# Expert weights by quarters of the ring: four chunks to a transfer, and one product row for the down projection

## The diff under test

A ring slot's four neighbours become one quarter of 4 MB, loaded by one transfer with one semaphore. To have long contiguous runs, a partition takes four neighbouring rows of the weights: 32 KB in one run for gate/up, two runs of 16 KB for down. The rows of a chunk are then every fourth row, so the columns of `hrow` and `ac` are written in the matching order. A quarter is refilled when all its four chunks have been used. The last expert's four down chunks remain single transfers (8 KB runs), with a semaphore each. The ring's loads 12 to 15 go out in one transfer after `s_bt` 24. The four down products of an expert stand in one row between the gate/up chunks 3 and 4.

```diff
-    CHUNKS += ([("gate_up", b, k) for k in range(4)] + [("down", b - 1, k) for k in range(2)]
-               + [("gate_up", b, k) for k in range(4, 6)] + [("down", b - 1, k) for k in range(2, 4)]
-               + [("gate_up", b, k) for k in range(6, 8)])
+    CHUNKS += ([("gate_up", b, k) for k in range(4)] + [("down", b - 1, k) for k in range(4)]
+               + [("gate_up", b, k) for k in range(4, 8)])
...
+QUADS = RING // 4
+SINGLE = PLACE["down", NE - 1, 0]
...
-        m_w = [sem(f"m_w{k}") for k in range(RING)]
+        m_w = [sem(f"m_w{k}") for k in range(QUADS)]
+        m_single = [sem(f"m_single{k}") for k in range(1, 4)]
...
-                eng.wait_ge(m_w[i % RING], 16 * (i // RING + 1))
+                if i % 4 == 0:
+                    eng.wait_ge(m_w[i // 4 % QUADS], 16 * (i // RING + 1))
+                elif i > SINGLE:
+                    eng.wait_ge(m_single[i - SINGLE - 1], 16)
                 return ring[i % RING]
...
+        def by_rows(f, a):
+
+            return f.rearrange("p (i n a) -> p i n a", a=a, n=P), lambda f: f.rearrange("p (i a n) -> p i n a", a=a, n=P)
...
-            def load_chunk(kind, e, k, slot):
+            def load_quarter(kind, e, k, slot):
+                f, w = quarter[slot][:, :], expert(d["w_" + kind], e)
                 if kind == "gate_up":
-                    sp.dma_start(ring[slot][:, :], expert(d["w_gate_up"], e)[P * k:P * k + P, :]).then_inc(m_w[slot], 16)
+                    ins = sp.dma_start(f, w[4 * P * k:4 * P * k + 4 * P, :].rearrange("(p a) n -> p (a n)", a=4))
                 else:
-                    sp.dma_start(half_rows(ring[slot][:, :]), expert(d["w_down"], e)[2 * P * k:2 * P * k + 2 * P, :].rearrange(
-                        "(a p) n -> p a n", p=P)).then_inc(m_w[slot], 16)
+                    ins = sp.dma_start(half_rows(f), w.rearrange("(g p a) n -> p g (a n)", g=2, a=4))
+                ins.then_inc(m_w[slot], 16)
...
             def load_next(first, last):
-                for i in range(first, last):
+                for i in range(first, min(last, SINGLE), 4):
                     kind, b, k = CHUNKS[i]
                     if i >= RING:
-                        sp.wait_ge(m_use, i - RING + 1)
-                    load_chunk(kind, b, k, i % RING)
+                        sp.wait_ge(m_use, i - RING + 4)
+                    load_quarter(kind, b, k // 4, i // 4 % QUADS)
+                for i in range(SINGLE, last):
+                    sp.wait_ge(m_use, i - RING + 1)
+                    load_single(i)
...
-            sp.wait_ge(s_bt, 20)
-            load_next(12, 14)
             sp.wait_ge(s_bt, 24)
-            load_next(14, 16)
+            load_next(12, 16)
             load_next(RING, len(CHUNKS))
...
-                down(b - 1, range(0, 2))
+                down(b - 1)
                 gate_up(b, range(4, 6))
-                down(b - 1, range(2, 4))
                 gather(b + 1)
...
-                nc.scalar.activation(hrow[0:r, c, 512 * g:512 * g + 512], hbanks[n][0:r, :], ACT.Copy,
+                rows, turned = by_rows(hbanks[n][0:r, :], 4)
+                nc.scalar.activation(turned(hrow[0:r, c, 512 * g:512 * g + 512]), rows, ACT.Copy,
                                      scale=rs[0:r, c:c + 1]).then_inc(s_hrev, 1)
...
-                v.tensor_tensor(ac[:, :], lin[:, :], sg[:, :], ALU.mult).then_inc(m_act, 1)
+                a = 2 if isinstance(b, int) and b == NE - 1 else 4
+                rows, turned = by_rows(lin[:, :], a)
+                v.tensor_tensor(turned(ac[:, :]), rows, by_rows(sg[:, :], a)[0], ALU.mult).then_inc(m_act, 1)
```

More of the change, by code:

```diff
@@ L261, in build_layer @@
         sg, ac, acT, yb = [at(n, k0 + 4 * C_NEG + 2048 * i, [P, 512]) for i, n in enumerate(("sg", "ac", "acT", "yb"))]
-        ring = [at(f"ring{k}", (wreg + 65536 + 8192 * k, wreg + 32768 + 8192 * (k - 4), p0 + 8192 * (k - 8),
-                                wreg + 8192 * (k - 12))[k // 4], [P, 2 * D]) for k in range(RING)]
+        quarter = [at(f"quarter{k}", first, [P, 8 * D]) for k, first in enumerate((wreg + 65536, wreg + 32768, p0, wreg))]
+        ring = [quarter[k // 4][:, 2 * D * (k % 4):2 * D * (k % 4) + 2 * D] for k in range(RING)]
         B = [bank(i) for i in range(8)]
@@ L403, in arrived @@
                 i = PLACE[kind, b, k]
-                eng.wait_ge(m_w[i % RING], 16 * (i // RING + 1))
+                if i % 4 == 0:
+                    eng.wait_ge(m_w[i // 4 % QUADS], 16 * (i // RING + 1))
+                elif i > SINGLE:
+                    eng.wait_ge(m_single[i - SINGLE - 1], 16)
                 return ring[i % RING]
             i = k if kind == "gate_up" else KT + k
-            after(eng, m_w[i], 16, b, 16 * (NE * 12 // RING + 1 - NE))
+            if i % 4 == 0:
+                after(eng, m_w[i // 4], 16, b, 16 * (NE * 12 // RING + 1 - NE))
             return ring[i]
+        def by_rows(f, a):
+            return f.rearrange("p (i n a) -> p i n a", a=a, n=P), lambda f: f.rearrange("p (i a n) -> p i n a", a=a, n=P)
         def used(eng, kind, b):
@@ L550, in expert, with load_single @@
                 return table[0][bass.ds(e, 1)].rearrange("a n m -> (a n) m")
-            def load_chunk(kind, e, k, slot):
+            def load_quarter(kind, e, k, slot):
+                f, w = quarter[slot][:, :], expert(d["w_" + kind], e)
                 if kind == "gate_up":
-                    sp.dma_start(ring[slot][:, :], expert(d["w_gate_up"], e)[P * k:P * k + P, :]).then_inc(m_w[slot], 16)
+                    ins = sp.dma_start(f, w[4 * P * k:4 * P * k + 4 * P, :].rearrange("(p a) n -> p (a n)", a=4))
                 else:
-                    sp.dma_start(half_rows(ring[slot][:, :]), expert(d["w_down"], e)[2 * P * k:2 * P * k + 2 * P, :].rearrange(
-                        "(a p) n -> p a n", p=P)).then_inc(m_w[slot], 16)
+                    ins = sp.dma_start(half_rows(f), w.rearrange("(g p a) n -> p g (a n)", g=2, a=4))
+                ins.then_inc(m_w[slot], 16)
+            def load_single(i):
+                kind, e, k = CHUNKS[i]
+                done = m_single[i - SINGLE - 1] if i > SINGLE else m_w[i // 4 % QUADS]
+                sp.dma_start(ring[i % RING][:, :], d["w_down"][0][e][2 * P * k:2 * P * k + 2 * P, :].rearrange(
+                    "(p a) n -> p (a n)", a=2)).then_inc(done, 16)
             def load_bias(b, e):
@@ L592, in extra @@
                 after(sp, m_use, 12, b)
-                for k in range(KT):
-                    load_chunk("gate_up", e, k, k)
+                for k in range(2):
+                    load_quarter("gate_up", e, k, k)
                 load_bias(b, e)
-                for k in range(4):
-                    load_chunk("down", e, k, KT + k)
+                load_quarter("down", e, 0, 2)
             extra_blocks(sp, extra)
```

## The program it belongs to

```python
D_MODEL = 1024; D_FF = D_MODEL; N_EXPERTS = 32; TOP_K = 4

def expert_block(args):
    xb, e = args                                     # the rows of one expert, x 1024
    hb = (xb @ w_gate_up[e] + b_gate_up[e]).astype(f32)          # (1024, 2048) per expert
    glu = jnp.minimum(hb[:, :D_FF], SWIGLU_LIMIT)
    lin = jnp.clip(hb[:, D_FF:], -SWIGLU_LIMIT, SWIGLU_LIMIT)
    act = (glu * jax.nn.sigmoid(SWIGLU_ALPHA * glu) * (lin + 1.0)).astype(xb.dtype)
    return act @ w_down[e] + b_down[e]                           # (1024, 1024) per expert
...
out = jnp.zeros((T + 1, D), f32).at[rows_t].add(ys.reshape(R, D) * rows_w[:, None])
```

## Where the time went without the edit

| | |
|---|---|
| time, median of 3 (lowest to highest) | 1450.17 us (1449.85 to 1450.7) |
| the profiled execution, its own time | 1450.08 us |
| its span | 1448.3 us |
| PE busy | 1387.2 us, 96% |
| DVE, ACT, POOL busy | 507.5, 255.3, 108.1 us |
| moved by DMA | 481.20 MB, mean 332 GB/s |
| gate/up loads (256) / down loads (128) | 1024 KB each, 22.4 / 23.5 us from issue to landing |

### Profiler output for the unedited kernel

How to read it: one execution, slowest core, us unless ns; L and a number is a source line. 1 busy time by engine, 2 the same in 40 slices (tenths; PEclk the granted TensorE clock), 3 DMA queues, 4 the chain that set the end, 5 groups by cost and what they waited for, 6 DMA issues and landing times.

```text
span 1448.3 us, 18174 instructions
## 1 busy us (share of the span) xinstructions
PE 1387.2 (96%) x7559; PEld 666.8 (46%) x7559; DVE 507.5 (35%) x1097; ACT 255.3 (18%) x465; POOL 108.1 (7%) x107
## 2 busy tenths in 40 slices
PE   8999999999999999999999999999999999999996
PEld 6888985477887433333333322333223232233321
DVE  5655244314112238234224322342222432224323
ACT  3443341122101311111011101110011110111112
POOL 0002110100000010001001000010000100001000
PEclk9999899999999999999999999999999999999998
DMA  7532537645549799999999999999999999999995
GB/s 237 194 126 84 155 95 235 207 149 181 176 165 395 291 396 416 417 416 417 417 417 416 416 417 418 417 416 416 417 417 417 417 417 416 419 417 416 416 416 203
DMA packets 131314, 481.20 MB, mean 332 GB/s; under 512 B 17599, under 2 KB 38511, under 8 KB 98035
## 3 DMA queue, kind: packets, MB, share of 16 engines
q1 hardware_dynamic: 130180, 478.61, 83.9%
q10 hardware_dynamic: 954, 1.07, 0.3%
q0 software_dynamic: 96, 0.33, 0.1%
HBM read 468.85 MB, written 11.26 MB: 332 GB/s over the span
## 4 chain that ended last, share of the span: by engine, by line
PE 64%; DMA 33%; DVE 2%; issue 0%; ACT 0%; DVEq 0%; ACTq 0%
DMA ring<-in_w_down 33%; PE bank L1213 14%; PE bank L1237 9%; PE bank L688 7%; PE bank L676 6%; PE bank L1190 6%; PE bank L1085 4%; PE bank L955 4%; PE bank L1108 2%; PE bank L1261 2%; DVE Ssg L2073 1%; PE bank L661 1%; PE bank L1198 1%; PE bank L948 1%; PE bank L1247 0%
## 5 line engine op out<-in xcount | busy, mean ns | idle before, releaser
L1213 PE MATMUL bank<-ring,xT 128*64 128x512 f32 x2048 | 478.6, 601 | 11.3 <-DMA ring<-in_w_gate_up 10.4
L1213 PEld LDWEIGHTS bank<-ring,xT 128*64 128x64 f32 x2048 | 133.4, 137 | 283.8 <-issue 243.3
L1237 PE MATMUL bank<-ring,acT 128*64 128x512 f32 x1024 | 236.6, 597 | 25.2 <-DMA ring<-in_w_down 24.5
L2300 DVE TENSOR_TENSOR glu<-bank,bgb 128x512 f32<-128x512 f32 x32 | 22.1, 691 | 617.0 <-PE bank L1213 617.0
L1237 PEld LDWEIGHTS bank<-ring,acT 128*64 128x64 f32 x1024 | 69.6, 137 | 183.3 <-issue 121.5
L688 PE MATMUL bank<-HT,wslot 128*128 128x264 f32 x512 | 119.3, 388 | 0.0
L1787 POOL PARTITION_BROADCAST bgb<-bgu x31 | 40.5, 1306 | 1006.3 <-DVE lin L2301 792.5
L688 PEld LDWEIGHTS bank<-HT,wslot 128*128 128x128 f32 x512 | 95.3, 190 | 19.6 <-issue 4.6
L1663 ACT COPY yb<-bank 128x512 f32<-128x512 f32 x32 | 18.8, 587 | 446.8 <-PE bank L1237 446.8
L1190 PE MATMUL bank<-hrow,O 128*64 128x512 f32 (+1 forms) x384 | 92.5, 599 | 0.3 <-DVE O L2231 0.3
L676 PE MATMUL bank<-HT,wslot 128*128 128x264 f32 x384 | 89.3, 393 | 0.8 <-DVE HT L1834 0.8
(11 more groups left out here) (414 smaller groups left out, 1136.0 us busy)
## 6 DMA issues: line engine op xcount, KB each, us to landing
ring<-in_w_gate_up SPq DMA_DIRECT2D x256, 1024.0 KB, 22.4
ring<-in_w_down SPq DMA_DIRECT2D x128, 1024.0 KB, 23.5
wslot<-in_w_in SPq DMA_DIRECT2D x17, 2048.0 KB, 8.2
out<-Ssg SPq DMA_DIRECT2D x8, 512.0 KB, 5.3
Ssr<-in_state_ret SPq DMA_DIRECT2D x4, 1024.0 KB, 10.4
out<-Ssr SPq DMA_DIRECT2D x4, 1024.0 KB, 8.2
wslot<-in_w_branch_b SPq DMA_DIRECT2D x2, 2048.0 KB, 7.9
wslot<-in_w_branch_a SPq DMA_DIRECT2D x2, 2048.0 KB, 7.8
```

The source lines that it names most:

```text
L1213: t = pe.matmul(B[part][64 * g:64 * g + 64, :], block_of(xT, k), w[:, D * part + 512 * g:D * part + 512 * g + 512], start=(k == 0), stop=( ...
L1237: t = pe.matmul(home[64 * g:64 * g + 64, :], block_of(acT, 2 * k + a), w[:, D * a + 512 * g:D * a + 512 * g + 512], start=(k == 0 and a == ...
```

## On the chip

Faster: a run takes 0.97% less time than it did.

The changed kernel takes 1436.36 us (median of 4 runs, 1433.77 to 1437.73) against 1450.01 us for the kernel before in the same comparison: a ratio of 0.9903, 95% interval 0.9886 to 0.9920. It is about 13.7 us faster, where 1455 us, slower, was forecast. The profiled execution took 1433.77 us, with a span of 1431.9 us.

The account below looks back on a forecast made before the run. The weight stream was taken to bound the expert stage: 1450.2 + 5.2 (later start) + 5.5 (longer end) - 6 (better rate) = 1455 us, 8 times in 10 between 1442 and 1463.

Parts of the forecast that it names:

- the stream bounds the stage: Expert stage, 820 to 1390 us: the weight stream bounds it, with a DMA share of 1.02 at 417 GB/s.
- refilling by whole quarters, four chunks at once, starts the stream later: Stream's start, 492 to 540 us: the first refill waits for four products; 15.6 MB moved instead of 17.8, costing 5.2 us.
- three products and a transpose of the activations move behind the landing of the last quarter: Stream's end, last expert but one: down chunks come together near 1420.5, adding three products and a turn, 5.5 us.
- longer runs bring 0.6% of the stream: Stream's rate: longer runs may help, allowed 0.6% of the 925 us of stream, a gain of 6 us.
- The first reading: Early windows: runs of 2 KB at 436 us and 4 KB at 468 us both reach 424 GB/s, so length is nothing.
- The second reading: Steady stream: 4 KB chunks come every 2.55 us or so; an expert's 30.4 us leaves 2.52 for 8 KB ones.
- The strongest way to the other side: Steady stream: longer runs bring it to 424 GB/s, 1.7% or 15 us, time 1445 us; chance of faster 0.26.

## Looking back

### Why the prediction was wrong

The forecast was 1455 us, slower; measured were 1436.4 us, faster. The main cause of the gain is the length of the runs, the stretches that are moved in one piece and that the profile counts as packets. In the expert stage the weight stream sets the pace, and each packet costs a DMA engine about 9.3 ns beside its bytes. The change takes an engine's packets for an expert from 128 to 32, the step from expert to expert falls from 30.39 to 29.50 us and the rate rises from 417 to 430 GB/s: 27.3 us over 30.7 experts. With the short runs put back, and all else of the change kept, the kernel took 1462.9 us at 417 GB/s. With the long runs kept and the transfers cut to 1 MB again it took 1435.9 us at 430 GB/s. Less the 11.9 us that the quarters cost, the 27.3 us would leave a gain of 15.4; measured were 13.7, with an interval of 11.6 to 16.5.

- That the stream bounds the stage, so that the time is its start, its bytes over its rate, and the work behind the last loads: right. Every kernel of the series kept a DMA share of 1.00 to 1.02 in the steady part.
- That refilling by whole quarters, four chunks at once, starts the stream later, for 5.2 us: right in its mechanism and about in its size. The first refill came 7.1 us later against the first product. With the short runs, at the rate of before, start and end together cost 11.9 us (1462.89 against 1451.03); 5.9 of that is the end in the traces, which leaves 6.0 for the start.
- That three products and a transpose of the activations move behind the landing of the last quarter, for 5.5 us: right, 5.9 us in the traces.
- That longer runs bring 0.6% of the stream, 6 us: this is the step that failed. It measured 27 us, 2.9% of the stream. It rested on two readings, and both were poor.

The first reading took two windows of 4 us, from 436 and from 468 us, both at 424 GB/s, as rates for runs of 2 KB and 4 KB. SyncE's own timeline of the kernel before shows what was on the queue:

```profile
428.31 0.37 SPq L527 DMA_DIRECT2D wslot<-in_w_out  x1
428.72 2.04 SPq L554 DMA_DIRECT2D ring<-in_w_gate_up  x4
442.55 0.38 SPq L527 DMA_DIRECT2D wslot<-in_w_out  x1
442.98 8.58 SPq L554 DMA_DIRECT2D ring<-in_w_gate_up  x8
...
458.33 3.25 SPq L556 DMA_DIRECT2D ring<-in_w_down  x2
```

The load of `w_out` ahead of this window, 2 MB in 2 KB runs, was issued at 428.31, and 2 MB loads of that shape land about 8 us after their issue; from about 436 us on the window holds gate/up, 8 KB runs. The two down chunks stand at the queue's end, behind eight gate/up chunks; the 2.1 MB that they hold fill the last 5 us until the stream stops, within the window from 472 to 476 us. So about half of the window from 468 us is gate/up again. Neither window says that run length is nothing. Windows this short scatter too much to be read as rates: the changed kernel shows 493 GB/s from 432 to 436 us and 393 from 436 to 440, where it sustained 430 later.

The second reading took the difference of a 4 KB and an 8 KB chunk, in the steady stream, as 0.03 us, which is some 4 ns a packet. It was found by subtraction: the expert's 30.4 us less four down chunks at 2.55, over eight. That charges the rest of the queue's work to the gate/up chunks, which may have hidden part of the difference; no run shows this by itself. Even so, 4 ns for 96 packets fewer over 30.7 experts would have been some 12 us, an estimate from these readings, and the forecast took half of it. The kernel before with 8 KB runs for down alone measured the price directly: 0.27 us an expert for 32 packets, 8.5 ns each, and 1441.7 us.

The strongest way to the other side named in the prediction, longer runs bringing the whole stream to the early 424 GB/s and the time to 1445 us, had the direction, but it too took 424 as the most that the engines give. The Trainium skill, "DMA: Bandwidth & Descriptors", section "Where 436 GB/s comes from", states a ceiling of 435 GB/s for the ports into the state buffer. The runs agree: at 430 GB/s an expert's 29.50 us carry 12.68 MB, and without its 32 packets at 9.3 ns, 0.30 us, it would be 434 GB/s, an estimate from these figures. No run shows whether it is the ports that bind.

For the size of a transfer, the Trainium skill, "DMA: Bandwidth & Descriptors", section "Rules for kernel authors", asks for at least 1 MiB. No run here loads the experts' weights in smaller ones. More than that brings next to nothing here: with equal runs, transfers of 1 MB and of 4 MB gave steps of 29.54 and 29.50 us.

What stays open is what the 9.3 ns are made of. That they go with the packets was shown; cutting the 32 KB runs to 8 KB, while 16 KB were still read from neighbouring places, brought the step to 29.94 us, as the count says, where the stretches read, counted alone, would give 29.65; but no run tells the reading side of an engine from its writing side.

### What to carry to other kernels

Where a profile shows the DMA engines busy throughout, look at the packets and not only at the bytes and the size of the transfers: giving each partition neighbouring rows, and turning the columns of the other operand to match, makes the runs four times as long at almost no cost. Coarser transfers are a separate choice with a price of its own, here 11.9 us at the start and the end of the stream, and the long runs did not need them: the kernel that kept 1 MB chunks and only lengthened the down runs already won 9.3 us without any later start or longer end. To size such a gain, divide a difference in sustained rate, over hundreds of microseconds, by the packets; a window of a few microseconds shows which loads happened to stand at the queue's head.

### What the hardware showed that was not expected

That a packet's price still counts at 4 to 32 KB was not expected: it is 9.3 ns beside the 0.15 us or so that a 4 KB packet takes (16 of them, an engine's share of a chunk, come in about 2.5 us). The time of an expert goes up in a line over 32, 80, 96 and 128 packets, to within 0.04 us in all six kernels.

The turned write of `ac` made its instruction on VectorE slower, from a mean of 692 ns before to 1092 ns with the same elements (groups of instructions, after; the median is 1066, and one of the 32 took 1918):

```profile
L2331 DVE TENSOR_TENSOR ac<-lin,sg 128x512 f32<-128x512 f32 x32 | 35.0, 1092 | 1.1
```

With the write put back in the order of before, along with the short runs, it took 692 ns again. It cost nothing visible: VectorE was busy 36% of the span, and the chain of waits that ended last has 2% of the span on VectorE, after as before.
